# One encoder layer with a mixture of experts: attention products turned, expert rows gathered in fp32 from x, router on x, another tail

### What is the reference?

```python
h = _rmsnorm(x, g_pre_mix[l]) * (1 + sc1[:, None, :]) + sh1[:, None, :]
z = h @ w_in[l]
...
p = jax.nn.softmax(s, axis=-1).astype(v.dtype)
return jnp.einsum('bhqk,bkhd->bqhd', p, v)
...
o = jnp.concatenate([o_a, o_b], axis=-1) @ w_o[l]
x = x + gt1[:, None, :] * _rmsnorm(o, g_post_mix[l])
h = _rmsnorm(x, g_pre_ffn[l]) * (1 + sc2[:, None, :]) + sh2[:, None, :]
...
logits = (xt @ w_router + b_router).astype(jnp.float32)
top_val, top_idx = lax.top_k(logits, TOP_K)
...
gu = xb @ w_gu[eb] + b_gu[eb]
gate = jnp.minimum(gu[:, :D_EXPERT], SWIGLU_LIMIT)
up = jnp.clip(gu[:, D_EXPERT:], -SWIGLU_LIMIT, SWIGLU_LIMIT)
glu = gate * jax.nn.sigmoid(gate * SWIGLU_ALPHA)
return ((up + 1) * glu) @ w_down[eb] + b_down[eb]
...
x = x + gt2[:, None, :] * _rmsnorm(f, g_post_ffn[l])
```

### What was edited?

In attention a group's exponentials are written over the scores, VectorE inverts their sums, GpSimd multiplies the group by them, and the products with v have v as the stationary operand, so that their result is already turned; the scores run four groups ahead instead of three. The router reads x itself, turned half by half; SC2 is folded into the router's weights, the root of the norm and a row for SH2 come in after the products. For the experts' rows GpSimd makes hs = x * SC2 in fp32; the selection carries the root, the gather has 16 fp32 products in place of 48 bf16 ones, and SH2 is added as a column by VectorE (shift_rows), where ScalarE copied. At the end two groups of filler products (keep_clock) are gone, the last unit comes in two halves, and the last norm is made by halves.

```diff
-            for i in range(3):
+            for i in range(4):
                 scores(i)
             def transposed(i):
-                pe.wait_ge(S["exp_ok"], i + 1)
+                pe.wait_ge(S["p_ok"], i + 1)
...
+            for i, (mixer, b, heads) in enumerate(GROUPS):
+                K, n = (b + 1) * P, len(heads)
+                p3 = p_sb[:, i % PB, :].rearrange("p (n k) -> p n k", n=n)
+                pool.wait_ge(S["inv_ok"], i + 1)
+                nc.gpsimd.tensor_tensor(p3, p3, sums_of(i).unsqueeze(2).to_broadcast([P, n, K]),
+                                        ALU.mult).then_inc(S["p_ok"], 1)
...
-                        last = mm(ps[:, 4 + part % 2, h * VD:(h + 1) * VD], pT[:, i % 2, j * P:(j + 1) * P],
-                                  vals[:, kb, h * VD:(h + 1) * VD], start=(kb == 0), stop=(kb == b))
+                        last = mm(ps[64 * (h % 2):64 * (h % 2) + 64, 4 + part % 2, (h // 2) * P:(h // 2 + 1) * P],
+                                  vals[:, kb, h * VD:(h + 1) * VD], pT[:, i % 2, j * P:(j + 1) * P],
+                                  start=(kb == 0), stop=(kb == b))
...
+            x1_turned(0)
             project(1, 1, range(KC)).then_inc(S["wo_ps"], 1)
...
+            pe.wait_ge(S["wr_sc_ok"], 1)
+            for k in range(KC):
+                last = mm(ps[:, 2, 0:E], cols[:, KC + k:KC + k + 1].to_broadcast([P, P]), wr[:, k, :],
+                          start=(k == 0), stop=(k == KC - 1))
+            last.then_inc(S["sh_ps"], 1)
...
+                    last = mm(ps[:, 0, t * E:(t + 1) * E], x1T[:, k, t * P:(t + 1) * P], wr_sc[:, k, :], start=(k == 0), stop=(k == KC - 1))
...
+            logits(0)
+            x1_turned(1)
+            logits(1).then_inc(S["lg_ps"], 1)
...
                 for k in chunks:
-                    n = 0
                     for t in range(TH):
-                        for i in range(3):
-                            last = mm(ps[:, GATE, k * SLOT:(k + 1) * SLOT], hb[:, t, i, k * P:(k + 1) * P],
-                                      sel[:, t, :], start=(n == 0), stop=(n == 5))
-                            n += 1
+                        last = mm(ps[:, GATE, k * SLOT:(k + 1) * SLOT], hs[:, t, k * P:(k + 1) * P], sel[:, t, :],
+                                  start=(t == 0), stop=(t == TH - 1))
...
-            gather(range(KC))
+            gather(range(KC // 2))
...
+            gather(range(KC // 2, KC))
+            keep_clock(1, 3)
...
-                    if ends:
-                        keep_clock(1 + d, TR)
+                    if ends and d == 0:
+                        keep_clock(1, TR)
...
-            keep_clock(1, TR)
             total = pe.value_load(tab[0:1, T_J + E:T_J + E + 1], min_val=E, max_val=JOBS)
...
                 for t in range(TH):
-                    last = v.tensor_scalar(sel[:, t, :], slots, posm[:, t, bass.ds(ex, 1)], None, ALU.is_equal)
+                    last = v.tensor_scalar(sel[:, t, :], slots, posm[:, t, bass.ds(ex, 1)], rstd[:, 2 + t:3 + t],
+                                           ALU.is_equal, ALU.mult)
...
+            def shift_rows(job):
+
+                dve.wait_ge(S["gath_ps"], job + 1)
+                v.tensor_tensor(xgT.rearrange("p (k s) -> p k s", k=KC), ps[:, 4, :].rearrange("p (k s) -> p k s", k=KC),
+                                cols[:, KC:2 * KC].unsqueeze(2).to_broadcast([P, KC, SLOT]), ALU.add).then_inc(
+                                    S["xg_ok"], 1)
...
                 v.tensor_copy(actT, ps[:, 7, :]).then_inc(S["actT_sb"], 1)
+                shift_rows(job + 1)
                 select_gates(ex, slots)
```

More of the change, by code:

```diff
@@ L57 @@
 SC_BANK = [0, 1, 6]
+PB = 6
 GROUPS = []
@@ L158, in build @@
         xn = take([P, TH, D], start=base_q)
-        s_sb = take([P, 3, 512], start=base_w)
-        p_sb = take([P, 3, 512], start=base_w + 1536)
-        pT = take([P, 2, 512], start=base_w + 3072)
+        p_sb = take([P, PB, 512], start=base_w)
+        pT = take([P, 2, 512], start=base_w + 512 * PB)
         assert base_w + 4096 <= base_q
-        o_sb = take([P, TH, D], start=base_q)
         b_gu_f = take([3 * E, 2 * F], start=base_qT)
         oT = hT
-        bc01 = take([P, 2, D], start=KC * SEQ)
-        h2 = take([P, TH, D], start=UNIT)
-        h2T = take([P, KC, SEQ], start=UNIT + TH * D)
+        bc1 = take([P, D], start=KC * SEQ)
+        scr = take([P, TH, D], start=UNIT)
+        x1T = take([P, KC, SEQ], start=UNIT + TH * D)
         bc2 = take([P, D], start=2 * UNIT)
@@ L177, in build @@
         base_hb = at[0]
-        hb = take([P, TH, 3, D], BF16)
+        hs = take([P, TH, D])
         bc_gt2 = take([P, D])
-        bc = {GT1: bc01[:, 0, :], SH2: bc01[:, 1, :], SC2: bc2, GT2: bc_gt2}
+        bc = {GT1: bc1, SC2: bc2, GT2: bc_gt2}
         xgT = take([P, KC * SLOT])
@@ L188, in build @@
         y_sb = take([P, 512])
-        sel = take([P, TH, SLOT], BF16)
+        sel = take([P, TH, SLOT])
         selG = take([P, TH, 2, SLOT])
@@ L208, in build @@
         jt = take([JOBS, 3 * E + 6])
+        lg_add = take([P, E])
         assert at[0] <= base_up + 2 * 512
@@ L224, in build, with nmax, sums_of @@
         ssq, rms, rstd = small[:, 44:52], small[:, 52:60], small[:, 60:68]
-        nmax = small[:, 68:80]
         rsum = small[:, 80:112]
-        rrec = small[:, 112:120]
         nb_neg = small[:, 120:122]
         gsum = small[:, 122:124]
+        def nmax(i, n):
+            at_n = (68, 72, 76, 112, 116, 124)[i % PB]
+            return small[:, at_n:at_n + n]
+        def sums_of(i):
+            mixer, b, heads = GROUPS[i]
+            first = (2 * mixer + b) * HEADS + heads[0]
+            return rsum[:, first:first + heads[-1] - heads[0] + 1:heads[1] - heads[0]]
         ones = small[:, 128:129]
         spare = small[:, 132:133]
+        part_sum = small[:, 64:68]
         ps = ctx.enter_context(nc.psum_tensor("ps", [P, 8, 512], F32))
@@ L237, in build @@
             "x", "c", "cst", "bada", "gain", "gcol", "wq", "wkv", "relb", "bgu", "adaA", "adaB", "winA", "winQ", "winK",
-            "winV", "gt1", "wo", "sh2", "sc2", "gt2", "rows", f"bc{GT1}", f"bc{SH2}", f"bc{SC2}", f"bc{GT2}", "wr", "bd")}
+            "winV", "gt1", "wo", "sh2", "sc2", "gt2", "rows", f"bc{GT1}", "brt", f"bc{SC2}", f"bc{GT2}", "wr", "bd", "dn_end")}
         for n in ("adaA", "adaB", "gt1", "sh2", "sc2", "gt2"):
@@ L256, in build @@
         rows_dram = nc.dram_tensor("rows", [len(SPREAD), D], F32).ap()
+        rows_of = {v: rows_dram[i] for i, v in enumerate(SPREAD)}
         x_v = x[0].rearrange("(t p) d -> p t d", p=P)
@@ L300, in load, with load_halves @@
             sp.dma_start(weights(m, u), src.rearrange("a p k n -> p (a k) n")).then_inc(arrived[place(m, u)], 16)
+        def load_halves(sp, e, m):
+            src = dn_v[e:e + 1, :, KC // 2:, :].rearrange("a p k n -> p (a k) n")
+            sp.dma_start(weights(m, UNITS - 1)[:, 0:2, :], src[:, 0:2, :]).then_inc(arrived[place(m, UNITS - 1)], 16)
+            sp.dma_start(weights(m, UNITS - 1)[:, 2:4, :], src[:, 2:4, :]).then_inc(L["dn_end"], 16)
         block = ctx.enter_context(nc.Block())
@@ L356, in _ @@
             load(sp, 0, 0, 5)
-            sp.wait_ge(S["wo_ps"], 2)
+            sp.wait_ge(S["wo_ps"], 2 * TH)
             load(sp, 0, 0, 2)
             load(sp, 0, 0, 3)
-            sp.wait_ge(S["h2_ok"], 2 * TH)
+            sp.wait_ge(S["x1_ok"], 2 * TH)
             load(sp, 1, 1, 0)
+            sp.wait_ge(S["lg_ps"], 1)
+            sp.wait_ge(S["x1_rms"], TH)
+            load(sp, 1, 1, 1)
+            sp.wait_ge(S["hs_ok"], TH)
             load(sp, 1, 1, 2)
-            sp.wait_ge(S["lg_ps"], 1)
-            sp.wait_ge(S["hb_ok"], 3 * TH)
-            load(sp, 1, 1, 1)
             sp.wait_ge(S["tab_ok"], 1)
@@ L375, in follow @@
                     sp.wait_ge(used[u], jobs_done)
-                    load(sp, e + ahead, (m + ahead) % TURN, nu)
+                    if isinstance(e, int) and (e + ahead, nu) == (E - 1, UNITS - 1):
+                        load_halves(sp, E - 1, (m + ahead) % TURN)
+                    else:
+                        load(sp, e + ahead, (m + ahead) % TURN, nu)
             with sp.Fori(0, E // TURN) as turn:
@@ L415, in _ @@
             nc.gpsimd.memset(small[:, 129:130], 0.0).then_inc(S["b3_ok"], 1)
[L418 to L424, removed]
@@ L426, in _, with row_out, row_spread @@
-            pool.dma_start(wr, w_router[0].rearrange("(k p) n -> p k n", p=P)).then_inc(L["wr"], 16)
-            pool.dma_start(brt, b_router.partition_broadcast(P)[:, 0, :]).then_inc(L["wr"], 16)
+            def row_out(v):
+                pool.wait_ge(S["mod_ok"], SPREAD[v])
+                pool.dma_start(rows_of[v].rearrange("(g n) -> g n", g=4), mod[0:P:32, v, :]).then_inc(L["rows"], 16)
+            def row_spread(v):
+                pool.dma_start(bc[v], rows_of[v].partition_broadcast(P)).then_inc(L[f"bc{v}"], 16)
@@ L428, in _ @@
+            row_out(SC2)
```

(191 more changed lines are left out.)

82 lines of the change are left out of this document (26 added, 56 removed).

### What did one profiled run look like?

The page is one execution under the profiler, slowest core; times in us unless marked ns, Lnnn a source line. Parts: engine busy times, 40 slices in busy tenths (PEclk is TensorE's granted clock), DMA queues, the critical chain, the costliest instruction groups (busy, mean ns, idle before and its releaser), DMA issues.

```text
span 1182.2 us, 17674 instructions
## 1 busy us (share of the span) xinstructions
PE 967.1 (82%) x7002; PEld 397.7 (34%) x7003; DVE 259.0 (22%) x551; ACT 188.8 (16%) x338; POOL 42.7 (4%) x33
## 2 busy tenths in 40 slices
PE   4897998999998666666799987667778699889976
PEld 2574755433333121112233332112222233323322
DVE  1167534312111111111112111111111112112113
ACT  1102524111211111111112111111111111211112
POOL 1070012000000000000000000000000000000000
PEclk9998998799999898887999997888989999989998
DMA  9989557799999999999999999999999993999994
GB/s 349 349 301 363 209 221 291 288 416 367 419 418 418 418 418 418 418 418 418 418 419 418 418 418 417 417 418 417 419 418 417 417 417 124 419 418 419 418 416 198
DMA packets 83955, 448.51 MB, mean 379 GB/s; under 512 B 4340, under 2 KB 6460, under 8 KB 51068
## 3 DMA queue, kind: packets, MB, share of 16 engines
q1 hardware_dynamic: 82684, 445.77, 93.2%
q0 software_dynamic: 832, 2.39, 0.6%
q10 hardware_dynamic: 416, 0.00, 0.0%
HBM read 447.09 MB, written 1.06 MB: 379 GB/s over the span
## 4 chain that ended last, share of the span: by engine, by line
SPq 45%; PE 35%; DMA 11%; DVE 4%; issue 3%; ACT 1%; POOL 0%; DVEq 0%; ACTq 0%; POOLq 0%
SPq L300 43%; DMA mem<-in_w_gu_dram 9%; PE ps L795 8%; PE ps L817 4%; PE ps L773 4%; PE ps L507 2%; PE ps L608 2%; PE ps L813 2%; DMA mem<-in_w_in_dram 2%; PE ps L452 1%; PE ps L520 1%; PE ps L741 1%; PE ps L499 1%; PE ps L636 1%; PE ps L659 1%
## 5 line engine op out<-in xcount | busy, mean ns | idle before, releaser
L773 PE MATMUL ps<-mem 128*32 128x512 f32 x1472 | 212.4, 718 | 104.8 <-DMA mem<-in_w_gu_dram 104.8
L795 PE MATMUL ps<-mem 128*64 128x512 f32 x896 | 201.0, 602 | 23.6 <-DMA mem<-in_w_gu_dram 23.6
L773 PEld LDWEIGHTS ps<-mem 128*32 128x32 f32 x1472 | 45.5, 121 | 247.8 <-DMA mem<-in_w_gu_dram 159.0
L795 PEld LDWEIGHTS ps<-mem 128*64 128x64 f32 x896 | 64.7, 138 | 152.7 <-issue 112.5
L1299 DVE TENSOR_SCALAR mem<-ps 64x512 f32<-64x512 f32 x23 | 15.7, 683 | 453.2 <-PE ps L773 453.2
L1011 ACT ACTIVATE mem<-mem 128x512 f32<-128x512 f32 x37 | 23.3, 630 | 511.7 <-DVE mem L1299 315.0
L817 PE MATMUL ps<-mem 128*64 128x512 f32 x448 | 99.2, 595 | 4.3 <-DVE mem L1313 4.3
L813 PE MATMUL ps<-mem 128*32 128x512 f32 x736 | 86.4, 601 | 14.3 <-DVE mem L1313 9.3
L741 PE MATMUL ps<-mem 64*128 64x512 f32 x296 | 78.0, 647 | 0.0
L1304 DVE TENSOR_SCALAR mem<-ps 128x512 f32<-128x512 f32 x14 | 9.7, 692 | 282.0 <-PE ps L795 282.0
L685 PE MATMUL ps<-mem 128*128 128x64 bf16 x1824 | 67.9, 196 | 0.0
(11 more groups left out here) (208 smaller groups left out, 673.6 us busy)
## 6 DMA issues: line engine op xcount, KB each, us to landing
mem<-in_w_gu_dram SPq DMA_DIRECT2D x128, 2048.0 KB, 25.6
mem<-in_w_down_dram SPq DMA_DIRECT2D x64, 2048.0 KB, 30.6
mem<-in_w_ada_dram SPq DMA_DIRECT2D x11, 2048.0 KB, 16.7
mem<-in_w_in_dram SPq DMA_DIRECT2D x3, 2048.0 KB, 19.1
mem<-in_w_o_dram SPq DMA_DIRECT2D x1, 4096.0 KB, 22.5
mem<-in_w_ada_dram SPq DMA_DIRECT2D x2, 1024.0 KB, 18.7
mem<-rows POOLq DMA_DIRECT2D x4, 512.0 KB, 5.7
mem<-in_w_in_dram SPq DMA_DIRECT2D x1, 1664.0 KB, 20.0
```

The source lines that it names most:

```text
L773: last = mm(ps[FEW * g:FEW * g + FEW, GATE, :], xgT[:, kk * SLOT:kk * SLOT + FEW], weights(m, u)[:, k, 512 * g:512 * g + 512], start=False ...
L795: last = mm(ps[SLOT * g:SLOT * g + SLOT, GATE + bank, :], xgT[:, kk * SLOT:(kk + 1) * SLOT], weights(m, u)[:, k, bank * F + 512 * g:bank * ...
```

### What were the times without the change?

| what | value |
|---|---|
| time, median of 3 runs | 1184.16 us |
| profiled execution: its own time | 1184.16 us |
| profiled execution: its span | 1182.2 us |
| TensorE busy | 967.1 us (82%) |
| VectorE busy | 259.0 us (22%) |
| ScalarE busy | 188.8 us (16%) |
| GpSimd busy | 42.7 us (4%) |
| moved by DMA, mean rate | 448.51 MB, 379 GB/s |
| rate in most slices of the expert phase | 416 to 419 GB/s |
| second norm, from the end of the projection: ScalarE square of 128x1024 | 1.12 us |
| the same: VectorE scaling of 128x1024 from PSUM | 1.29 us |
| the same: VectorE residual add of 128x1024 | 1.24 us |
| the same: VectorE last adds of SH2, two of 128x512, on the path | 2.62 us |
| last chain in attention: VectorE passes over one group of scores (L1157, L1160) | 0.70 and 0.69 us |
| a full job, its gate products to the next job's | 253.50 to 279.22 us |
| end of the last products to the end of the span | 1173.21 to 1182.2 us |

### What did the forecast say?

Most of the span was taken as bound by the expert weight stream at 418 GB/s, save for three near-standstills. Start -8, gathers +5 and +4, tail -2 sum to -1; with some clock hope, 1182 us, 1174 to 1190.

### Faster or slower?

New time over old: 1.0129, so slower.

The changed kernel takes 1198.63 us (median of 4 runs, 1194.23 to 1203.57), the kernel before 1184.06 us in the same comparison. The ratio is 1.0129, with a 95% interval of 1.0097 to 1.0162: slower by 1.3%, above the range that was given. The profiled execution took 1203.57 us, its span is 1201.5 us.

The account below looks back on a forecast made before the run.

Parts of the forecast that it names:

- the hope for the clock: In the router: some hope that less idle TensorE raises the clock; no size of its own in the sum.
- the last stall: At 980 to 1000 us: weight stream almost wholly still, TensorE busy throughout; two longer gathers before its end cost 4 us.
- The gather: Per expert job: sixteen fp32 products take about 4 us, 2.2 more a job; 5 us and 4 us in two stretches.
- the first stall of the weights: At 280 to 290 us, for a few microseconds; some three longer gathers between the first job and it cost 5 us.
- The start: Projection to logits 9.5 us shorter, first fp32 gather and its shift give 1.5 back: first job 8 us earlier.
- attention as even: In attention: removed turning of outputs is paid for by the GpSimd pass and x's turning inside the projection; no change.
- The tail: At the end: filler ahead of the second down unit, 1.99 us, goes; halved last norm even; 2 us saved.
- The way to the other side: In full-job runs and attention: longer jobs make stalls, attention waits for GpSimd; 8 us more, 1190 us; slower 0.30.

### Why was the prediction wrong?

The prediction was 1182 us, 1174 to 1190: a start 8 us earlier, 9 us for a longer gather, a tail 2 us shorter, a sum of -1 us. That sum by itself gives 1183; the last microsecond is the hope for the clock. 1198.63 us were measured, slower by 1.3%.

**The main cause stood in no term of the sum.** The step that failed is the one that took the loop over experts as unchanged but for its gather, and called everything free where the stream of expert weights bounds. The change makes TensorE's code ahead of the loop shorter, and so moves the loop's head from about instruction 2000 to 1954 (counted from the program: four instructions for an fp32 product, two for a bf16 one or a turning). In the changed kernel TensorE's code is loaded again in each turn of the loop: 92 instruction packets of 16 KB in place of 19, and nine idle times of 4.59 to 10.68 us at the return to the head. With 26 tiny products added ahead of the loop, in time that TensorE had free, the packets fall to 18 and the changed kernel from 1198.96 to 1184.7 us, the time of before (1182.75 us there) within the noise. With 40 of them in the kernel before, which has none of the change, the packets rise to 93 and that kernel goes from 1182.75 to 1196.01 us. So 13 to 14 us come from the place of the loop. What is left, +2 us, is near the sum of -1, though two of its terms missed.

The Trainium skill, page "Runtime: NRT & Kernel Launch", section "Instruction fetch mechanics", says that TensorE's instruction memory holds 128 KiB, 2048 instructions, is a FIFO and is filled in blocks of 16 KiB. The packets of 16,384 bytes agree. The same section speaks of a window of two pages beyond which a taken branch waits for a load. Here the measurement decides: the loop of before, some 1,726 instructions and nearly seven such blocks long, ran from 273 to 1124 us without one packet. By the counts, the kernels whose loop lies between 2000 and 3726 load nothing in it: the kernel before, and the changed one with 26 or with 34 tiny products ahead. The two with loops at 1954 to 3584 (the changed kernel) and 2159 to 3885 (the kernel before with 40) load in every turn. That fits loops that may touch seven blocks of 256 and not eight, but only if 48 to 93 instructions ahead of the loop are missing from the count; taken as it stands, the count would put the loop of before in eight blocks. The border is argued and not shown. Shown is that the place of the loop decides.

Why idle times that the ring of weight units should hide cost so much can be read in part from when the weights were delivered. Two profiles start alike, that of the changed kernel with a span of 1193.4 us and that with the 26 tiny products added, 1177.6 us. Of the 15.8 us between them, 0.6 have arisen when 70 MB of weights are delivered and 1.6 more at 110 MB, around the first return to the head, where TensorE still bounds; 2.2 come in a new stall at 220 to 230 MB, 5.0 little by little in the rest of the way from 110 to 370 MB, where the stream is full, 5.0 at the last stall, and 1.4 behind it. The slow part is more than the bytes: 73 packets are 1.2 MB, 2.9 us at 418 GB/s. How the small packets slow the large ones, and why the last stall takes 5.0 us more, isn't settled.

**The gather was sized rightly.** The prediction took 4 us for sixteen fp32 products with 128x128 stationary values, from the products with v, where 48 bf16 ones took 1.72; measured 3.82. It put the cost at 5 us ahead of the first stall of the weights and 4 at the last. With the code loading taken away by the tiny products, the stream loses 5.3 us on the kernel before between 70 and 110 MB and 3.4 between 370 and 380 MB. When the gather then also left out one of its two tiles of tokens, and took 2.0 us a job, 10.6 us more were taken off between the profiled runs, somewhat over the 9 of the sum.

**The start was mixed.** Predicted 8 us earlier; the first gate product of the first job comes 5.4 us earlier in one profile (216.77 to 211.33 us) and 11.0 in another, where TensorE's clock came back sooner. In the first, the way from the projection to the logits fell from 16.7 to 10.0 us, 6.7 and not 9.5. About half of that miss is the clock: eight of the logits' products took 3.46 us at a granted clock of 0.50, where the other eight had taken 1.95 at 1.00. In the same profile the first gather and what follows gave back 2.8 and not 1.5; and the projection ended 1.5 us earlier, where I had taken attention as even. The clock stood at its lower level for 17.1 us about the router before, and for 23.9 us in the one profile and 10.2 in the other after. So the hope that less idle time would raise the clock held in one of the two; why in one and not in the other is open.

**The tail was right in size, in part by luck.** 2 us were predicted for a filler that goes; from the last gate unit's arrival to the end it took 25.7 us before and 24.0 after. The down products and the fillers among them took 2.3 us less and the end 0.3 less, but the way to the down products took 1.0 us more, with the longer gather in it, which the sum did not count here.

**The way to the other side was the wrong one.** As the strongest way to a slower kernel, 1190 us, the prediction named new stalls from the longer job, and attention waiting for GpSimd. Attention with its projection ended 1.5 us earlier. One new stall appeared, 2.2 us at 220 to 230 MB, but with the tiny products ahead of the loop it is gone, and the kernel before gets one of 1.7 us when they are added to it: it belonged to the code loading.

### What carries over to other kernels?

When a change adds or removes instructions on an engine that runs a long loop, compare the instruction queue's packets before looking at anything else. A loop whose code just fits can fall out of what the engine holds though its code became shorter, and a few idle instructions ahead of it put it back. Then judge the change itself with the loop where it was: here the balance without the loading was a start 5 to 11 us earlier, by how soon TensorE's clock came back, against a gather that costs about 9 us in the two stretches where TensorE, not the stream, sets the pace. The swap of 48 bf16 products for 16 fp32 ones, with 128x128 stationary and 64 moving columns, was no saving: the gather went from 1.72 to 3.82 us a job.

### What did the runs show of the hardware that was not expected?

- At TensorE's return to the head of this loop, 0 to 1.55 us of idle time stood that nothing in the profile explains when no code was loaded (the kernel before), and 4.59 to 10.68 us when it was (the changed kernel).
- Sixty instruction packets of 16 KB, most about 1.07 us long, go with a full weight stream's loss of 5.0 us over 250 MB.
- The changed kernel has two groups of runs, 6 to 8 us apart. Its two profiles, one of each group, differ in how long the clock stays at 1.2 GHz about the router, 23.9 and 10.2 us.
